# Bounded indirect fetches and scatters in the expert layer of a two-block model

### What does this kernel compute?

```python
def hierarchical_moe(h, w_rg, b_rg, w_re, b_re, w_e_gate, w_e_up, w_e_down):
    ...
    p_grp = jax.nn.softmax((t @ w_rg + b_rg).astype(jnp.float32), axis=-1)
    g_val, g_idx = lax.top_k(p_grp, 1)
    ...
    e_val, e_idx = lax.top_k(p_exp, EXPERT_TOP_K)      # EXPERT_TOP_K = 2
    e_val = e_val / jnp.sum(e_val, axis=-1, keepdims=True)
    weight = g_val * e_val
    eid = g_idx * EXPERTS_PER_GROUP + e_idx             # 4 groups of 4 experts
    gate = jnp.sum(jax.nn.one_hot(eid, N_EXPERTS, dtype=jnp.float32) * weight[..., None], axis=1)
    act = jax.nn.silu(jnp.einsum('nd,edf->nef', t, w_e_gate)) * jnp.einsum('nd,edf->nef', t, w_e_up)
    act = act * gate[:, :, None].astype(act.dtype)
    out = jnp.einsum('nef,efd->nd', act, w_e_down)      # w_e_gate, w_e_up: 16 x 1024 x 256
```

### Which lines change?

Empty slots now carry a row number outside the tensor, and both kinds of indirect DMA get a bound and leave out rows beyond it. For a fetch an empty slot's number is 1024 with a bound of 511 (filled slots get their token's number by an offset in the token table and an addition of 1024). For a scatter it is the former spare number, with a bound of 1024; the spare rows of YT are gone. Since rows of empty slots in XSL are no longer written, GpSimd clears XSL once, after the router's matmuls.

```diff
+NO_ROW = 2 * S
...
-        YT = [nc.dram_tensor(f"YT{h}", (1 + 2 * S + 16 * P, S), F32, kind="Internal").ap() for h in range(2)]
+        YT = [nc.dram_tensor(f"YT{h}", (1 + 2 * S, S), F32, kind="Internal").ap() for h in range(2)]
...
         @block.gpsimd
         def _(pool):
+            pool.wait_ge(s["rt_lg"], 1)
+            nc.gpsimd.memset(XSL[:, :, :], 0.0).then_inc(s["xs_clear"], 1)
+            pool.wait_ge(s["xs_clear"], 1)
             pool.wait_ge(s["stored"], 16 * TT)
...
-                    nc.gpsimd.indirect_dma_start(XSL[:, e, :], None, XD, at_row).then_inc(s[f"in_row{e}"], 16)
+                    nc.gpsimd.indirect_dma_start(XSL[:, e, :], None, XD, at_row, bounds_check=S - 1,
+                                                 oob_is_err=False).then_inc(s[f"in_row{e}"], 16)
...
-                        nc.gpsimd.indirect_dma_start(YT[h], at_row, YB[:, h, e, :], None).then_inc(s[f"y_out{h}"], 16)
+                        nc.gpsimd.indirect_dma_start(YT[h], at_row, YB[:, h, e, :], None, bounds_check=2 * S,
+                                                     oob_is_err=False).then_inc(s[f"y_out{h}"], 16)
...
-                    link(v.memset(rows_in[:, :], 0))
+                    link(v.memset(rows_in[:, :], NO_ROW))
...
-                        v.tensor_copy(rows_in[:, e - 1:e], mb[:, (e - 1) % 2, 2 * e - 2:2 * e - 1]).then_inc(s["f_idx"], 1)
+                        v.tensor_scalar(rows_in[:, e - 1:e], mb[:, (e - 1) % 2, 2 * e - 2:2 * e - 1], float(NO_ROW), None,
+                                        ALU.add).then_inc(s["f_idx"], 1)
...
-                v.tensor_copy(rows_in[:, 4 * g:4 * g + 4], rows[:, :, 0])
+                v.tensor_scalar(rows_in[:, 4 * g:4 * g + 4], rows[:, :, 0], float(NO_ROW), None, ALU.add)
...
-        "token": np.repeat(i + P * np.arange(TT)[None], 2, axis=1) + np.arange(2 * TT)[None] % 2,
+        "token": np.repeat(i + P * np.arange(TT)[None], 2, axis=1) + np.where(np.arange(2 * TT)[None] % 2, 1, -NO_ROW),
```

### What does the profiler show before the change?

One profiled execution on the slowest core, in us unless ns is written; L12 is line 12 of the kernel. 1 busy time (PEld: TensorE's weight loads), 2 busy tenths in 40 slices (PEclk: granted clock), 3 DMA queues, 4 the chain that ended last, 5 costly groups with the idle time before them and its releaser, 6 DMA issues.

```text
span 1655.9 us, 26753 instructions
## 1 busy us (share of the span) xinstructions
PE 1530.4 (92%) x11012; PEld 1284.9 (78%) x11012; DVE 1093.5 (66%) x1661; ACT 705.5 (43%) x1057; POOL 57.3 (3%) x52
## 2 busy tenths in 40 slices
PE   5999988998999999999999999999999888788892
PEld 4889777876878888888878787787898667788892
DVE  5831776686499637637689997455765445677775
ACT  5422444443344333323454222234344346367773
POOL 0000000000000000000000000000000000232121
PEclk9999999999999999999999999999999999999996
DMA  6220000002412222222312222232243103688995
GB/s 249 102 94 9 2 3 3 2 3 78 170 59 102 81 98 102 102 102 85 119 56 98 102 98 81 102 115 102 77 153 134 70 26 112 212 273 324 333 343 209
DMA packets 37832, 189.74 MB, mean 115 GB/s; under 512 B 4305, under 2 KB 4433, under 8 KB 24401
## 3 DMA queue, kind: packets, MB, share of 16 engines
q1 hardware_dynamic: 30672, 167.08, 28.1%
q0 software_dynamic: 4864, 16.78, 2.8%
q10 hardware_dynamic: 2176, 4.19, 0.8%
HBM read 175.46 MB, written 12.58 MB: 114 GB/s over the span
## 4 chain that ended last, share of the span: by engine, by line
PE 70%; DVE 17%; DMA 4%; ACT 4%; issue 3%; POOL 0%; SPq 0%; POOLq 0%; DVEq 0%; ACTq 0%
PE acc L474 18%; PE acc L476 18%; PE acc L475 18%; DMA raw<-wstream 3%; DVE CA L2439 2%; PE acc L725 2%; PE mb L725 1%; DVE wl L1958 1%; DVE wl L1970 1%; ACT wh L1254 1%; PE acc L1032 1%; PE mb L556 1%; DVE sqa L1887 1%; PE mb L610 1%; ACT wh L1267 1%
## 5 line engine op out<-in xcount | busy, mean ns | idle before, releaser
L474 PE MATMUL acc<-XH,wh 128*128 128x512 f32 x1008 | 396.3, 393 | 2.2 <-DVE wl L1970 1.3
L476 PE MATMUL acc<-XH,wl 128*128 128x512 f32 x1008 | 392.4, 389 | 0.0
L475 PE MATMUL acc<-XL,wh 128*128 128x512 f32 x1008 | 392.2, 389 | 0.0
L1267 ACT ACTIVATE wh<-raw 128x2048 fp32r<-128x2048 f32 x99 | 189.3, 1914 | 242.0 <-DMA raw<-wstream 242.0
L1970 DVE TENSOR_TENSOR wl<-raw,wh 128x2048 fp32r<-128x2048 f32 x99 | 226.1, 2287 | 67.2 <-ACT wh L1267 64.0
L474 PEld LDWEIGHTS acc<-XH,wh 128*128 128x128 f32 x1008 | 189.2, 188 | 44.6 <-issue 3.2
L475 PEld LDWEIGHTS acc<-XL,wh 128*128 128x128 f32 x1008 | 189.2, 188 | 40.8 <-issue 1.9
L476 PEld LDWEIGHTS acc<-XH,wl 128*128 128x128 f32 x1008 | 189.2, 188 | 39.6
L1288 ACT ACTIVATE ev<-acc 128x512 f32<-128x512 f32 x146 | 85.5, 597 | 216.7 <-PE acc L476 187.2
L1958 DVE TENSOR_TENSOR wl<-raw,wh 128x1024 fp32r<-128x1024 f32 x96 | 116.5, 1223 | 39.7 <-ACT wh L1254 39.3
L1254 ACT ACTIVATE wh<-raw 128x1024 fp32r<-128x1024 f32 x96 | 100.7, 1059 | 32.1 <-DMA raw<-wstream 31.7
(11 more groups left out here) (533 smaller groups left out, 2768.2 us busy)
## 6 DMA issues: line engine op xcount, KB each, us to landing
raw<-wstream SPq DMA_DIRECT2D x99, 1024.0 KB, 4.8
raw<-wstream SPq DMA_DIRECT2D x96, 512.0 KB, 6.1
YG<-YT ACTq DMA_DIRECT2D x8, 512.0 KB, 6.0
XT<-xT SPq DMA_DIRECT2D x2, 1024.0 KB, 9.7
XT<-xT SPq DMA_DIRECT2D x1, 2048.0 KB, 7.8
XD<-HN SPq DMA_DIRECT2D x4, 512.0 KB, 2.6
out<-XTK SPq DMA_DIRECT2D x4, 512.0 KB, 2.6
cst<-consts SPq DMA_DIRECT2D x1, 1230.0 KB, 18.5
```

The source lines that it names most:

```text
L474: mm(out_, a[0], b[0], start=start, stop=False)
L475: mm(out_, a[0], b[1], start=False, stop=False)
L476: return mm(out_, a[1], b[0], start=False, stop=stop)
L1267: actv(wh[:, n % RING].rearrange("p a b c -> p (a b c)"), raw[:, n % RING, :], ACT.Copy).then_inc(hi_done, 1)
```

### How fast was the old version?

| | |
|---|---|
| time, median of 3 runs | 1659.87 us (1659.46 to 1661.07) |
| span of the profiled execution | 1655.9 us |
| TensorE busy | 1530.4 us (92%) |
| VectorE busy | 1093.5 us (66%) |
| ScalarE busy | 705.5 us (43%) |
| GpSimd busy | 57.3 us |
| DMA, all queues | 189.74 MB |
| of this the software queue q0 (indirect) | 16.78 MB |
| indirect fetches of XSL | 16, mean 1254 ns on GpSimd |
| indirect scatters to YT | 32, mean 1157 ns on GpSimd |

### What was predicted before the run?

The prediction took the DMA engines as tightest in the expert stage (share 0.92), with TensorE close behind. Gains of 9.5 us on weight waits and 2.5 us at the end, less 0.5 us, made 11.5 us: 1648.4 us, range 1635 to 1658.

### Faster or slower?

Change in run time: -0.46%.

The changed kernel took 1655.44 us (median of 6 runs, 1651.62 to 1658.26), the kernel before 1661.33 us in the same session: a ratio of 0.9954, 95% interval 0.9935 to 0.9974. A second comparison, on another occasion with 8 runs, gave 1656.25 us against 1660.90 us, 0.9974 (0.9960 to 0.9988). By the medians the change gains 5.9 and 4.7 us, by the ratios 7.6 and 4.3 us, where 11.5 us were forecast.

A forecast was written before the change was run, and what follows sets the result against it.

The forecast's parts named there:

- Half of the software queue's bytes go: Expert stage and scatter: 1024 of 2048 slots are filled, so the change removes 8.39 MB of the queue's 16.78 MB.
- the ceiling: DMA engines: the removed 8.39 MB cost 23 us of all sixteen engines at present; only what shortens a wait counts.
- A quarter of the long waits for the weights comes back, 9.5 us: Expert stage: a quarter of 37.8 us in four long pieces of the weight stream is gained, 9.5 us.
- the four long waits: Weight stream in the chain of waits: pieces of 8.92, 11.86, 8.72 and 8.33 us, 37.8 us together.
- TensorE and the splits hold the rest: Expert stage: TensorE's work and VectorE's splits follow close behind the weight stream, whose long pieces are partly the transfer itself.
- 2.5 us at the end: Last scatters, landing 6.84 us after the last issue: with half of the rows, 2.5 us come off.
- 0.5 us for the clear: Before the first fetch: clearing the slots' buffer on idle GpSimd may slow VectorE's routing, a loss of 0.5 us.
- The milder rival: DMA engines: neighbouring partitions share one, some keep full load, weights wait; only 3 to 5 us gained; no separate chance.
- the sum: Whole kernel: 9.5 us from weight waits plus 2.5 us at the end less 0.5 us for the clear, 11.5 us.
- the likeliest case: Whole kernel: 11.5 us gained, so 1648.4 us; faster was given 0.80.
- The bounds test on GpSimd: Last eight indirect instructions, 0.96 us each: testing bounds might add 1 us to each, 8 us at the end.
- The way to a slower kernel: Bounds tests lengthen GpSimd's indirect instructions: about 1664 us if the stream gained little; slower given 0.09.

### Why was the forecast right in direction and too large?

**The main cause.** The change gains because rows of empty slots no longer occupy the DMA engines that stream the experts' weights: the indirect queue's bytes went from 16.78 MB to 8.40 MB between 1415 and 1640 us, and ScalarE's wait for arriving weights was 31.7 us and 27.0 us in two traces with all rows moved, 19.0 us and 24.0 us in two traces with the change, and 13.0 us with no rows moved. It was shown by halves: with only the fetches bounded the kernel took 0.9970 of the time before, with only the scatters bounded 0.9977, and with all bytes moved but different rows read for the empty slots 1.0000. The net gain is 5.9 us in one comparison and 4.7 us in a second one, by the medians; at one granted clock, 4.8 us and 3.9 us (an estimate from the runs, as the clock differs between them by up to 1%). It is that small because of two things: clearing the slots' buffer on GpSimd takes 2.3 us of the path to the first fetch, and the rows that remain load the DMA engines unevenly, as the filled slots are the first partitions. The same rows in an order even over the partitions, with one table of constants changed, gave 1650.5 us where the changed kernel took 1656.3 us beside it, and the wait for weights was 14.2 us instead of 24.0 us. That the weights wait for the fullest engines is the reading of this; the even order also fills the packets of the scatters otherwise, which no run separates from it.

**Half of the software queue's bytes go.** Right: 8.38 MB of 16.78 MB, and 22 of 46 us of all engines, where 23 us were called the ceiling. The packets don't go, which wasn't foreseen: 4864 with all rows, with half and with none. They are small ones, though, and with no rows at all they take 1.2% of the engines.

**A quarter of the long waits for the weights comes back, 9.5 us.** The mechanism was right, and the size was a guess, of the right order. The time before less the time after, with the clear's 2.3 us added, is 7 us (4.7 + 2.3) to 8 us (5.9 + 2.3); with the clear left out altogether the kernel took 1651.3 us against 1661.0 us, 9.6 us less, of which 6.7 us remain at one clock. That one of these meets the 9.5 us is luck: the four long waits from which a quarter was taken are no steady measure, as all waits of over 5 us for the weights on the same chain sum to 49.1 us before and to 32.9 us and 55.7 us in two traces after. With no rows moved, 16.7 us came back (14.4 + 2.3) of the 46 us of engine time, about a third, the shorter landing at the end included. That TensorE and the splits hold the rest, as the forecast said, is likely and was not tested.

**2.5 us at the end, as the last scatters carry half of the rows.** This step failed. The last scatter landed after 6.61 us, 6.84 us before. A scatter without any row takes 4.93 us to land, so only 1.9 us could be had; and with the filled slots on the first partitions almost none of that came. A load issued among the last scatters landed there in two halves: eight of its sixteen increments at 3.9 to 4.2 us after the last scatter's issue, the other eight at 5.5 to 5.9 us. In the even order all sixteen came at 3.9 to 4.6 us, and the last scatter's landing was 5.81 us.

**0.5 us for the clear.** Mis-sized: 2.3 us. VectorE's two multiplications took 3.94 us instead of 0.88 us, because the first of them ends only when GpSimd's 3.51 us clear is done, and the routing stands behind them; with the clear left out they took 0.88 us again. The Trainium skill, page "SBUF — State Buffer", section "SBUF: two separate sides", says of the port pair that VectorE and GpSimd share that it is an "exclusive lock": when a VectorE instruction uses both pairs of ports, the later of the two engines waits in full. The trace agrees as to the wait, with the first multiplication, which began 0.25 us behind the clear, at 3.55 us, ending 0.3 us behind it, while the additions ahead of it, over before the clear began or running as it began, kept their 0.7 us each. That GpSimd idles at that time was read rightly; that VectorE was on the path there was not priced.

**The milder rival, neighbouring partitions that share an engine.** It was given 3 to 5 us in place of the sum, and the measured 4.7 to 5.9 us is nearer to it than to the 11.5 us of the likeliest case. The two halves of the landing show that half of the engines carry the rows, and the even order shows that this costs time. An order in steps of 8 partitions landed in two halves as well (3.3 to 4.1 us and 5.3 to 5.8 us) and gained nothing over the changed kernel (0.9978 of the time before). The Trainium skill, page "DMA: Bandwidth & Descriptors", section "The descriptor swizzle", gives for one 1 MiB transfer to 128 partitions the dealing `engine = 8 * (partition >> 6) + ((partition >> 2) & 7)`. By that the first 64 partitions are on eight of sixteen engines, the first 64 slots in steps of 8 are on eight as well, and the even order has four of its first 64 slots on each engine. The landings of the three agree; which engine moved which row the traces don't say. So the forecast named this rival rightly, but its sum left it out.

**The bounds test on GpSimd.** The way to a slower kernel didn't come: of the last eight in line, a bounded scatter took 0.98 us, an unbounded one 0.96 us.

What stays open is how much of the remaining wait for weights, 14.2 us in the even order against 13.0 us with no rows, any arrangement of rows could still remove; two single traces don't say. It is also open how much of the even order's gain comes from its scatters' packets, most of which carry one row of 2 KB where the changed kernel's carry two rows or none.

### What carries over to other kernels?

Leaving out rows of an indirect DMA frees bandwidth for whatever shares the DMA engines, but look at which partitions the remaining rows occupy: filled slots packed onto the first partitions keep some engines fully loaded, and a permutation of the slots, free of charge in a table, was worth about as much here as the change itself (5.7 us beside 4.7 us in the same session, 4.4 us beside 3.9 us at one clock). The end of a queue of small scatters hardly gets shorter with fewer bytes, as most of a landing is paid without any. And a one-time clear on an idle engine isn't free where VectorE is on the path at that moment: place it where VectorE waits, or leave it out where stale finite values do no harm.

### What wasn't expected of the hardware

- Rows that the bound leaves out keep their packets, of 4 or 8 bytes: 4864 packets in the software queue with 16.78, 8.40 and 0.04 MB.
- An indirect scatter of which no row is written still lands 4.93 us after its issue, when all rows make it 6.84 us.
- The same 8.40 MB of rows cost the kernel 5.7 us more or less by the partitions on which they lie (1656.25 and 1650.52 us).
- With rows on half of the partitions, a load issued among their scatters landed in two groups of eight of its sixteen increments, over 1.2 us apart; with the same rows spread evenly, in one.
- A 3.51 us clear by GpSimd held one VectorE instruction for all of its time, 3.55 us instead of 0.48 us.
